# Small VectorE pieces, broadcast products and GpSimd stores in a decoder block kernel

## What was changed

- Weight tokens by chunk: each of the eight 512-column pieces of a projection weight has its own dependency, and part of the conversions move from VectorE to ScalarE.
- VectorE side work in small pieces: the end of a head becomes a list of twelve steps in a queue (fnq), handed out one a tile, in turn with the pooling chain's steps (dq). A pooling product starts only when dq is empty. The triangle multiply of a diagonal tile is issued one tile before its use.
- Broadcast products: four operations on 128 columns with a scalar each become one on 512 with a broadcast operand.
- Residuals go through six buffers instead of four and are stored by GpSimd's queue instead of SyncE's; the ring refills the slot that has just come free, with the pool weights ahead of the output weights; the token tile of the last group has a place of its own.
- The drain's order of the first MLP norm and of weight loads is set anew.

```diff
-        t_wm = [M.tok(o, 8192, "wm") for o in o_wm]
+        t_wm = [M.toks(o, 8192, 8, "wm") for o in o_wm]
...
-                               reads=[t_wm[0], th[r]], writes=[tb[bi]])
+                               reads=[t_wm[0][kc], th[r]], writes=[tb[bi]])
...
-        conv_wm(0, wv, 0, "dve")
         NA[1](); NB_[1]()
+        conv_wm(0, wv, 0, "dve", (0, 1))
+        conv_wm(0, wv, 0, "act", (2, 3))
...
-                A[2] = both(A[2], lambda: conv_wm(2, wq, 0, "dve"))
-                A[3] = both(A[3], lambda: conv_wm(2, wq, 1, "dve"), first_q)
+                A[0] = both(A[0], lambda: conv_wm(2, wq, 0, "act"))
+                A[1] = both(A[1], lambda: conv_wm(2, wq, 1, "act"))
+                A[3] = both(A[3], first_q)
...
-        o_xr = [Q0 + 12288, Q0 + 14336, T0 + 63488, T0 + 65536]
+        o_xr = [Q0 + 12288, Q0 + 14336, T0 + 63488, T0 + 65536, Q0 + 8192, Q0 + 10240]
...
+        o_hTs = {3: o_hT3, 2: o_hT3, 1: o_hT3, 0: R[0] + 24576}
+        hT3 = {k: view(o, [4, 8, 128], BF16) for k, o in o_hTs.items()}
...
-            seq += [("fo", n) for n in range(8)]
-            seq += [("wo", 0), ("wu", 0), ("wo", 1)] if s > 0 else [("wo", 0), ("wo", 1)]
-        seqi = [0]
-
-        def ring_next():
-            if seqi[0] < len(seq):
-                ring_load(*seq[seqi[0]])
-                seqi[0] += 1
-
-        use = [0]
-
-        def ring_use():
-            k = use[0] % 3
-            use[0] += 1
-            return k
+            seq += [("fo", n, s) for n in range(8)]
+            seq += [("wu", 0, s), ("wo", 0, s), ("wo", 1, s)] if s > 0 else [("wo", 0, s), ("wo", 1, s)]
+
+        def ring_next(k):
+            if seq:
+                ring_load(k, *seq.pop(0))
...
+            g_["chain"] = True
...
-            flush_dq(1)
             if pe_ns[0] < ready[0]:
...
-                    if fq[0].get("rest", 0) > 0:
-                        fq[0]["rest"] -= 1
+                    if fq[0].get("chain") and (dq or tile_no[0] < dq_t[0] + 2):
...
+        def xk(n):
+            return n % 4 if n < 8 else (n - 8) % 6
...
-                P.emit("sync", I("dma_start", out=x1s[r0:r0 + 128, hf * 512:(hf + 1) * 512], in_=xr[k]),
-                       reads=[T[f"xr{k}"]], writes=[t_x1d[s][blk]], stream=f"sx{s}")
+                P.emit("pool", I("dma_start", out=x1s[r0:r0 + 128, hf * 512:(hf + 1) * 512], in_=xr[k]),
+                       reads=[T[f"xr{k}"]], writes=[t_x1d[s][blk]], stream=f"sx{k}")
...
-            return [oo_[0], us[0], oo_[1], oo_[2], us[1], p_[0], oo_[3], oo_[4], us[2], p_[1], oo_[5], oo_[6], us[3], p_[2], oo_[7], p_[3]]
+            return [us[0], oo_[0], oo_[1], us[1], p_[0], oo_[2], oo_[3], us[2], p_[1], oo_[4], oo_[5], us[3], p_[2], oo_[6], oo_[7], p_[3]]
...
+        def emit_tri(tl):
+            if tl["d"] == 0 and tl["r"] == 0:
...
-        def fin1b(idx):
+        def head_end(idx, s, h):
             k = idx % 2
             rz = small[:, 56 + 8 * k:64 + 8 * k].rearrange("p (i c) -> p i c", c=2)
-            P.emit("dve", I("reciprocal", out=rz, in_=Oev[:, :, :, 128]), reads=[t_Oev], writes=[t_rz])
-            P.emit("dve", I("tensor_scalar", out=rz[:, :, 1], in0=rz[:, :, 1], scalar1=small[:, 3:4], scalar2=None, op0=ALU.mult),
-                   reads=[t_rz, t_lamc], writes=[t_rz])
-            for i in range(4):
-                P.emit("dve", I("tensor_scalar", out=tmp[:, i, :], in0=Oev[:, i, 0, 0:128], scalar1=rz[:, i, 0:1],
-                                scalar2=None, op0=ALU.mult), reads=[t_Oev, t_rz], writes=[t_t])
-
-        def fin1c(idx):
-            k = idx % 2
-            rz = small[:, 56 + 8 * k:64 + 8 * k].rearrange("p (i c) -> p i c", c=2)
-            for i in range(4):
-                P.emit("dve", I("scalar_tensor_tensor", out=oo[:, i, :], in0=Oev[:, i, 1, 0:128], scalar=rz[:, i, 1:2],
-                                in1=tmp[:, i, :], op0=ALU.mult, op1=ALU.add), reads=[t_Oev, t_rz, t_t], writes=[t_o])
...
+        def head_end(idx, s, h):
             k = idx % 2
             rz = small[:, 56 + 8 * k:64 + 8 * k].rearrange("p (i c) -> p i c", c=2)
+            rs = small[:, 80:84]
+
+            def wide(v):
+                return v.unsqueeze(2).broadcast_to([128, 4, 128])
+
+            def q1():
+                P.emit("dve", I("reciprocal", out=rz, in_=Oev[:, :, :, 128]), reads=[t_Oev], writes=[t_rz])
+                P.emit("dve", I("tensor_scalar", out=rz[:, :, 1], in0=rz[:, :, 1], scalar1=small[:, 3:4], scalar2=None, op0=ALU.mult),
+                       reads=[t_rz, t_lamc], writes=[t_rz])
+
+            def q2():
+                P.emit("dve", I("tensor_tensor", out=tmp, in0=Oev[:, :, 0, 0:128], in1=wide(rz[:, :, 0]), op=ALU.mult),
+                       reads=[t_Oev, t_rz], writes=[t_t])
+
+            def q3():
+                P.emit("dve", I("tensor_tensor", out=oo, in0=Oev[:, :, 1, 0:128], in1=wide(rz[:, :, 1]), op=ALU.mult),
+                       reads=[t_Oev, t_rz], writes=[t_o])
+
+            def q4():
+                P.emit("dve", I("tensor_tensor", out=oo, in0=tmp, in1=oo, op=ALU.add), reads=[t_t], writes=[t_o])
+
+            def q5(i):
+                P.emit("dve", I("scalar_tensor_tensor", out=tmp[:, i, :], in0=oo[:, i, :], scalar=1.0, in1=oo[:, i, :],
                                 op0=ALU.mult, op1=ALU.mult, accum_out=small[:, 72 + i:73 + i]),
                        reads=[t_o], writes=[t_t, t_ssq])
 
+            def q7():
                 P.emit("dve", I("tensor_scalar", out=rs, in0=small[:, 72:76], scalar1=1.0 / 128, scalar2=EPS, op0=ALU.mult, op1=ALU.add),
                        reads=[t_ssq], writes=[t_rs])
                 P.emit("pool", I("tensor_tensor", out=rs, in0=rs, in1=mhalf, op=ALU.pow), reads=[t_rs, t_small], writes=[t_rs])
 
+            def q9():
+                assert onstate[0] is None
+                onstate[0] = idx
+                P.emit("dve", I("tensor_tensor", out=oo, in0=oo, in1=wide(rs), op=ALU.mult), reads=[t_rs], writes=[t_o])
+
+            def q10():
+                P.emit("dve", I("tensor_tensor", out=on, in0=oo, in1=subgv.unsqueeze(1).broadcast_to([128, 4, 128]), op=ALU.mult),
+                       reads=[t_o, t_subg], writes=[t_on])
+
+            def nop():
+                pass
+            return [q1, q2, q3, q4, lambda: (q5(0), q5(1)), lambda: (q5(2), q5(3)), q7, nop, nop, q9, q10,
+                    lambda: prio.append(lambda: fin3(idx, s, h))]
+
+        fnq = []
+        turn = [0]
+
+        def lazy_step():
+            turn[0] += 1
+            if dq and (turn[0] % 2 or not fnq):
+                flush_dq(1)
+                if tile_no[0] < ends[11]:
+                    return
+            if fnq:
+                fnq.pop(0)()
...
-                offs = (1, 4, 7, 11, 14, 16) if idx < 11 else (1, 3, 5, 8, 10, 12)
-                for off, fn in zip(offs, (fin1b, fin1c, fin1d, fin1e, fin2)):
-                    at(e + off, lambda idx=idx, fn=fn: fn(idx))
-                at(e + offs[5], lambda idx=idx, s=s, h=h: prio.append(lambda: fin3(idx, s, h)))
+            at(e, lambda idx=idx, s=s, h=h: fnq.extend(head_end(idx, s, h)))
...
+            if i + 1 < NT:
+                emit_tri(tiles[i + 1])
...
-                pump(BUD[tiles[i]["s"]])
+                pump(BUD[tiles[i]["s"]] + (4 if tiles[i].get("last") else 0))
+                lazy_step()
...
+        load_hT(0)
+        sched = {1: [LD2[1]], 13: [NA2[0], lambda: fnq.append(LD2[2])], 17: [NA2[1], lambda: fnq.append(LD2[3])]}
+        for i in range(4):
+            sched.setdefault(6 + 5 * i, []).append(lambda i=i: load_w(1, 0, i))
+        ahead = {33: NB2[0], 32: NA2[2], 28: NB2[1], 27: NA2[3], 22: load_g2, 20: NB2[2], 8: NB2[3]}
```

More of the change, by code:

```diff
@@ L294, in first_consts @@
             P.emit("sync", I("dma_start", out=cstv, in_=cst), writes=[t_cst], stream="ld_cp")
+            LD[1]()
             P.emit("sync", I("dma_start", out=small[:, 24:38], in_=smalls), writes=[t_small, t_g1c], stream="ld_c0")
@@ L463, in piece @@
                                        start=(kc == 0), stop=(kc == 7)),
-                               reads=[t_wm[1]] + th, writes=[tb[bi]])
+                               reads=[t_wm[1][kc]] + th, writes=[tb[bi]])
                     flush_pend(1)
@@ L474, in q_piece @@
                                        rhs=hT[:, kc, 0:128], start=(kc == 0), stop=(kc == 7)),
-                               reads=[t_wm[2], th[0]], writes=[tb[bi]])
+                               reads=[t_wm[2][kc], th[0]], writes=[tb[bi]])
                 flush_pend(1)
@@ L509, in conv_wm @@
                     P.emit("act", I("activation", out=w_[:, kc, :], in_=stgv[i][:, kc, :], func=AF.Copy, scale=sc),
-                           reads=[t_stg[i][hk], t_g1c], writes=[t_wm[i]])
+                           reads=[t_stg[i][hk], t_g1c], writes=[t_wm[i][kc]])
                 else:
                     P.emit(eng, I("tensor_scalar", out=w_[:, kc, :], in0=stgv[i][:, kc, :], scalar1=sc, scalar2=None, op0=ALU.mult),
```

(121 more changed lines are left out.)

7 lines of the change are left out of this document (2 added, 5 removed).

## The program it belongs to

```python
h = rmsnorm(x, g1)
u, q, k, v, gl = split(h @ w_in)                 # 512, 512, 512, 512, 2048
pooled = trailing_mean(u, windows 2/4/8/16 per group) - u
ya = (pooled @ pool_w per group * pool_scale) @ w_branch_a
q, k = rmsnorm(q), rmsnorm(k)                    # 4 heads x 2 halves x 64
a = softmax(q0 k0 - alibi, causal) - lam * softmax(q1 k1 - alibi, causal)
yb = (rmsnorm(a @ v, subln_g) * (1 - lambda_init)) @ w_branch_b
g = sigmoid(gl + gate_b)
x = x + (g0 * ya + g1 * yb) @ w_out
x = x + relu(rmsnorm(x) @ w_ff1) ** 2 @ w_ff2
```

## Where the time went without the edit

| | |
|---|---|
| median of 3 runs | 1879.49 us |
| range of the runs | 1755.0 to 1917.79 us |
| the profiled execution's own time | 1750.83 us |
| its span (slowest core, core 4) | 1749.3 us |
| spans of the 8 cores | 1734.4 to 1749.3 us |
| mean granted TensorE clock | 0.978 |
| TensorE busy | 1558.4 us (89%) |
| ScalarE busy | 977.2 us (56%) |
| VectorE busy | 652.7 us (37%) |
| GpSimd busy | 42.8 us (2%) |
| TensorE busy in the first 60 us | 31.38 us |
| TensorE busy, 1320 to 1500 us | 179.10 us |
| TensorE busy, 1500 to 1749 us | 244.20 us |

### One profiled run, no edit

One profiled execution on the slowest core, in us unless ns is written; L12 is line 12 of the kernel. 1 busy time (PEld: TensorE's weight loads), 2 busy tenths in 40 slices (PEclk: granted clock), 3 DMA queues, 4 the chain that ended last, 5 costly groups with the idle time before them and its releaser, 6 DMA issues.

```text
span 1749.3 us, 33089 instructions; the slowest of 8 cores (1734.4 to 1749.3 us)
## 1 busy us (share of the span) xinstructions
PE 1558.4 (89%) x11943; PEld 963.5 (55%) x12112; DVE 652.7 (37%) x1280; ACT 977.2 (56%) x1394; POOL 42.8 (2%) x74
## 2 busy tenths in 40 slices
PE   4788888899989799998889996786789999999999
PEld 2444444458868677776667664532334444444444
DVE  3565555532420511223333345554326142151230
ACT  4576666679989798887678874621204031040220
POOL 0000000000000000000000000000000000000000
PEclk9899999999999999999999999998899999999999
DMA  7345555317652313345432134356453120211102
GB/s 238 117 136 135 140 136 134 108 55 194 146 143 45 92 25 59 88 92 133 97 115 104 37 115 157 109 189 194 158 161 135 59 86 24 86 37 48 49 1 84
DMA packets 77471, 186.48 MB, mean 107 GB/s; under 512 B 38960, under 2 KB 39600, under 8 KB 73136
## 3 DMA queue, kind: packets, MB, share of 16 engines
q1 hardware_dynamic: 75040, 163.25, 29.5%
q0 software_dynamic: 2272, 21.11, 7.1%
HBM read 179.22 MB, written 47.32 MB: 130 GB/s over the span
## 4 chain that ended last, share of the span: by engine, by line
PE 60%; ACT 19%; issue 7%; DVE 7%; DMA 5%; SPq 1%; another core or an unknown queue 1%; ACTq 0%; DVEq 0%; POOL 0%; POOLq 0%
PE psum L173 60%; ACT arena L173 19%; DVE arena L173 7%; DMA x1s<-arena 2%; DMA arena<-xkv 1%; SPq L173 1%; DMA arena<-wch 1%; DMA arena<-wub 0%; ACTq L163 0%; DMA arena<-corr 0%; DMA arena<-g2b 0%; DVEq L163 0%; ACT L173 0%; SPq L163 0%
## 5 line engine op out<-in xcount | busy, mean ns | idle before, releaser
L173 PE MATMUL psum<-arena 128*128 128x129 bf16 (+3 forms) x11943 | 1558.4, 288 | 187.0 <-DVE arena L173 107.4
L173 PEld LDWEIGHTS psum<-arena 128*128 128x128 bf16 x12112 | 963.5, 99 | 781.4 <-issue 260.2
L173 ACT ACTIVATE arena<-psum,arena 128x1024 bf16<-128x1024 f32 (+4 forms) x708 | 638.1, 955 | 222.6 <-PE psum L173 201.2
L173 ACT ACTIVATE arena<-psum 128x512 bf16<-128x512 f32 (+1 forms) x292 | 171.0, 593 | 426.2 <-PE psum L173 370.0
L173 DVE SCALAR_TENSOR_TENSOR arena<-psum,arena 128x512 bf16<-128x512 f32 (+1 forms) x240 | 168.6, 710 | 273.1 <-ACT arena L173 193.5
L173 ACT ACTIVATE arena<-arena 128x1 f32<-128x1 f32 (+4 forms) x310 | 167.5, 550 | 63.6 <-PE psum L173 14.1
L173 DVE COPY arena<-psum 128x1024 bf16<-128x1024 bf16 (+5 forms) x162 | 97.3, 602 | 209.3 <-PE psum L173 207.3
L173 DVE TENSOR_TENSOR arena<-arena 128x512 bf16<-128x512 f32 (+6 forms) x133 | 91.0, 687 | 109.0 <-ACT arena L173 81.1
L173 DVE TENSOR_SCALAR arena<-arena 128x1024 bf16<-128x1024 f32 (+4 forms) x194 | 84.3, 435 | 73.6 <-ACT arena L173 52.7
L173 DVE SCALAR_TENSOR_TENSOR arena<-arena 128x128 f32<-128x128 f32 (+4 forms) x226 | 95.6, 423 | 37.6 <-POOL arena L173 18.0
L173 DVE SCALAR_TENSOR_TENSOR arena<-arena,psum 128x512 f32<-128x512 f32 x64 | 43.5, 686 | 160.2 <-PE psum L173 156.1
(11 more groups left out here) (8 smaller groups left out, 7.5 us busy)
## 6 DMA issues: line engine op xcount, KB each, us to landing
arena<-xkv SPq DMA_DIRECT2D x64, 512.0 KB, 5.2
arena<-wch SPq DMA_DIRECT2D x32, 768.0 KB, 5.1
w_b<-w POOLq DMA_DIRECT2D x32, 512.0 KB, 6.1
arena<-w_b SPq DMA_DIRECT2D x32, 512.0 KB, 6.9
arena<-x1s SPq DMA_DIRECT2D x32, 512.0 KB, 4.6
arena<-w_gc SPq DMA_DIRECT2D x8, 1024.0 KB, 10.8
arena<-xkv SPq DMA_DIRECT2D x32, 256.0 KB, 4.0
arena<-wob SPq DMA_DIRECT2D x8, 1024.0 KB, 5.1
```

Of the source, the lines that this page charges most:

```text
L173: return lambda e: getattr(e, name)(*a, **k)
```

## Expected

TensorE was taken to bound the kernel, nearly always busy from 1320 us on. 1755 - 20 (attention) - 19 and 6 (drain) - 5 (start) + 8 (new waits) = 1713 us, 8 in 10 between 1686 and 1746.

## On the chip

Change in run time: -4.6%.

The changed kernel takes 1672.89 us (median of 4 runs, 1670.53 to 1673.83). Against the kernel before the ratio is 0.9541, with a 95% interval of 0.9515 to 0.9566: 4.6% faster. By that the change brings 80.5 us.

What follows compares the result with a forecast made beforehand.

Steps and rivals of the forecast that it cites:

- 20 of the 56.8 us back: Attention: TensorE waits 56.8 us for VectorE in 39 waits; smaller pieces and later pooling products win back 20 us.
- Head ends: Late in attention: bursts of small VectorE instructions at head ends and pooling chains cause the longest waits; no size of its own.
- Drain: 19 us of waits and 6 us of clock: Drain: loads wait behind stores in one queue; 19 of 22.5 us of waits go, about 6 us of clock return.
- Start: 5 us: Kernel start: products begin after the first weight chunk and two conversions leave VectorE, saving 5 us.
- New waits: 8 us: Drain and GpSimd: more side work falls into the drain, stores queue with GpSimd's powers; about 8 us added.

## Afterwards

### Why the forecast had the direction right and the size half

The kernel came 80.5 us faster (ratio 0.9541, 0.9515 to 0.9566), at 1672.89 us. The forecast was 1713 us with a range from 1686 to 1746: right that it would be faster by over 2%, but the 42 us that it took off 1755 us are about half of the change measured, and the time lies below the range.

**The main cause.** Half of the gain, 41.0 of 80.5 us, comes from keeping VectorE's queue free in attention, and most of that from when pooling products are issued: the TensorE products that follow each pooling chain, the VectorE sums of the pooling branch. With the old pacing of the pooling chain put back into the changed kernel it was 27.0 us slower; with the new pacing as the only change to the kernel before, that one was 28.9 us faster. Before, a pooling product was issued while the next chain was going into VectorE's queue; its eviction, the copy out of PSUM, then stood behind up to 3.9 us of sums, and TensorE stood 2.2 to 4.6 us at a time for the only PSUM bank that side work has there. Now the product is held until the chain's queue is empty. With the old pacing, the old place of one gate bias instruction (below) and the old VectorE work at the end of a head all put back together, 41.0 us were lost.

**The step that failed: "20 of the 56.8 us back" in attention.** The mechanism was right, bursts of small VectorE instructions delay the eviction that frees a bank, but the term was half of what the runs give, 41.0 us. Three things were missed. The waits behind VectorE fell from 56.8 to 10.4 us, that is by four fifths and not by a third: thirteen gaps of over 2 us made 44.9 us of them, and the changed kernel has none of these, so a blanket share was the wrong way to size them. The clock was counted in the drain alone, though three attention stages had 0.97, 0.97 and 0.94 granted and have 0.99, 1.00 and 1.00 now; TensorE's busy time in them fell by 1.7, 6.8 and 10.0 us (the last with 30 matmuls fewer). And the halving of the gate bias went unnoticed: a single VectorE instruction of 0.17 us, which waited 10.43 us (core 3) for its load at the head of the queue; with it alone put back the kernel was 8.1 us slower. The forecast saw the longest waits late in attention, but the longest of the 39, 5.7 us, is this one, at 521.57 us, and six of the thirteen gaps lie before 900 us.

**Head ends.** The forecast put this VectorE work at the end of each head beside pooling as the cause of the longest waits, and it is the bulk of the diff. With the old head ends alone put back the kernel was 5.3 us slower, an amount that overlaps the uncertainty. And the kernel before, with nothing but the new pacing of the pooling chain, kept its old head ends and had no wait behind VectorE of 1.4 us or more in attention but the one at the gate bias; so the long waits were pooling's. A head now takes five operations of 0.69 us on 512 columns, four of them broadcast products, where three sets of four on 128 took 1.15 to 1.41 us a set: some 0.5 us less of VectorE a head. The Trainium skill, "VectorE: DVE Perf Modes", section "Why `tensor_tensor` can't do 2×_2P or 4×", has an operation on two tensors shut out of the mode that reads one tensor through both read ports. The trace agrees: such an operation took 0.69 us for 512 columns, one with a scalar 0.75 us for 1024 (both from float32 in SBUF). So what is saved looks like the fixed cost of the fewer instructions (no run isolates it).

**Drain: 19 us of waits and 6 us of clock.** The stretch became 13.6 us shorter while it took over 30 matmuls (6.5 us), so about 20 us, near the 25 us forecast: TensorE's idle time in it fell from 33.0 to 17.9 us, the granted clock rose from 0.89 to 0.96. The reason given, stores and loads in one queue, was only partly right, so the near agreement is in part luck: with the stores back on SyncE and four buffers the kernel lost 13.7 us, half of that in the drain and half in the MLP, where a norm waited 11.84 us for residual rows and TensorE 8.2 us behind it; the wait for a gate weight chunk grew from 5.20 to 7.3 us and not back to 17.39. What took the rest of that wait away (the refill of the slot that is free, or the token tile of its own) wasn't tried.

**Start: 5 us.** The projection is 9.0 us shorter. TensorE's first value product starts at 13.94 us instead of 19.81, which is 5.9 us of it; where the other 3 us come from is open, and no run isolates any of it.

**New waits: 8 us.** There were few: 2.92 us for output weights in the drain, in place of the 5.12 us for the pool weights, and the 2.75 us left at the place of the gate bias instruction. The 30 matmuls (6.5 us) that moved into the drain left the last attention stage, 22.5 us shorter, by the same amount; moved work was charged as if it were added.

**What is left over.** 41.0 us of attention, 13.7 us of stores and buffers and 9.0 us of start make 64 of 80.5 us, where the 9.0 us are a stage's length in one profile each and not a run of their own. The other 17 us must come from the rest of the change: the ring's order, the token tile of the last group, the order of the drain, the earlier triangle multiply and the larger budget at a head's last tile. They weren't taken apart, so no share of theirs is shown.

### What to carry to other kernels

When an engine that is 37% busy holds up the one that bounds the kernel, look at what stands ahead of the late instruction in its queue: one instruction that waits for a load, or a chain that nobody needs yet, ahead of an eviction that frees the only buffer. Give such work to the queue when its inputs are there, and issue a product only when the chain that would stand ahead of its eviction is through; here that brought 27 to 29 us, the smaller pieces at the end of a head about 5. Size such a change place by place from the timeline, with the low clock behind each gap, not as a share of a total.

### What the runs showed of the hardware that was not expected

The granted clock fell with the gaps. Before, core 3, two stretches with TensorE idle for most of them (gaps of 8.39 and 15.78 us); the clock is the third number from the right:

```profile
512.85:523.05 10.20, 3.71 (x27) 3.25 (x28) 2.11 (x6) 1.16 (x3) 0.00 (x0) 0.50 0.71 181
1219.41:1236.50 17.09, 3.59 (x9) 1.34 (x10) 0.00 (x0) 0.00 (x0) 0.00 (x0) 0.50 0.63 228
```

It was 0.50, the lower of the two levels (1.2 GHz), in both, and went on past the gap: matmuls ran from 519.33 on, and the stretch ends at 523.05. The Trainium skill, "TensorE: Matmul & The Clock Gate", section "Part 1: The HAM clock gate (the "warmup" mystery)", has an idle array fall to that level and activity release it; the trace agrees, at 0.50 behind the gaps and 1.00 in the MLP without them. In this kernel gaps of a few microseconds in attention, behind another engine, were enough to take the granted clock of a whole stage to 0.97, and closing them by the new pacing of the pooling chain alone brought it to 1.00 in the heads of s = 2.

Also unexpected: GpSimd's 32 residual stores cost it little (0.56 us each on its timeline), and the changed kernel's waits of TensorE name GpSimd nowhere.
